# An encoder layer with gated linear attention: the next head's projections and decay gate moved between a head's state and output steps

### What does this kernel compute?

```python
b = jnp.cumsum(logg, axis=2)              # running sum of the decay gate in a chunk
b_last = b[:, :, -1:]
q_in = q * jnp.exp(b)
k_in = k * jnp.exp(-b)
k_out = k * jnp.exp(b_last - b)
scores = jnp.einsum('bnihd,bnjhd->bnhij', q_in, k_in)      # masked afterwards
o_intra = jnp.einsum('bnhij,bnjhv->bnihv', scores, v)
def step(state, xs):
    q_c, k_c, v_c, decay_c = xs
    o_c = jnp.einsum('bihd,bhdv->bihv', q_c, state)
    state = decay_c[..., None] * state + jnp.einsum('bjhd,bjhv->bhdv', k_c, v_c)
    return state, o_c
...
logg_f = jax.nn.log_sigmoid((gf @ w_gate_f + b_gate_f)) / GATE_TAU
ob = rmsnorm(o_f + o_b, gla_norm) * jax.nn.silu(og)
yb = ob @ w_proj_b
```

### Which lines change?

The decay step is cut in four (`soft`, `cumul`, `decay`, `decay2`), and those of the next head are put between the heavy steps of a head, with the next head's value projection spread among them. The gate's weights are loaded at `cumul`. The value tile gets a second buffer in the last head's columns of the output tile. The output gates of heads 0 and 1 move into the last head's stretch and are kept whole; those of heads 2 and 3 go through a ring of four, and the multiplication by the gate is a step of its own (`ob`). The transposes of the outputs come last, spread among the first mixing projections.

```diff
-    def chain(h):
-        r = [S(kind="z", h=h, d=d, s=s) for d in range(2) for s in range(2)] if h else []
-        return r + [S(kind="decay", h=h)]
...
+    steps += [S(kind=k, h=0) for k in ("soft", "cumul", "decay", "decay2")] + proj("qkb", 1)
     for h in range(GH):
-        steps += chain(h)
-        if h:
-            steps += proj("vb", h)
-        if h + 1 < GH:
-            steps += proj("qkb", h + 1)
-        steps += heavy(h)
+        r = heavy(h)
+        if h + 1 < GH:
+            steps += [S(kind="z", h=h + 1, d=d, s=s) for d in range(2) for s in range(2)]
+            r = r[0:3] + [S(kind="soft", h=h + 1)] + r[3:13] + [S(kind="cumul", h=h + 1)] + r[13:25] + [S(kind="decay", h=h + 1)] + r[25:]
+            steps += interleave(r, proj("vb", h + 1))
+            steps.append(S(kind="decay2", h=h + 1))
+            steps += proj("qkb", h + 2) if h + 2 < GH else proj("og", 0)
+        else:
+            steps += interleave(r, proj("og", 1))
     steps.append(S(kind="gstat"))
-    for h in range(GH):
+
+    obT = lambda h: [S(kind="obT", h=h, i=i) for i in range(NT)]
+    for h in (2, 3):
         r = proj("og", h)
-        steps += r[:NT] + [S(kind="obT", h=h, i=i) for i in range(NT)] + r[NT:]
+        for i in range(NT):
+            steps += [r[i], S(kind="ob", h=h, i=i)]
+            if i % 2:
+                steps.append(S(kind="ob", h=0, i=3 * (h - 2) + i // 2))
+        steps += r[NT:]
+    steps += interleave([S(kind="ob", h=1, i=i) for i in range(NT)] + obT(0) + obT(1) + obT(2) + obT(3), proj("ma", 0) + proj("mb", 0))
     for m in range(4):
-        for name in ("ma", "mb", "pa", "pb"):
+        for name in ("ma", "mb", "pa", "pb") if m else ("pa", "pb"):
             steps += proj(name, m)
...
-        vb = at("vb", [P, NT, DV], F32, 154)
+        vb0 = at("vb", [P, NT, DV], F32, 154)
+        vb = [vb0[:, :, :], o_gla[:, :, (GH - 1) * DV:GH * DV]]
+        og_kept = [at("og0", [P, NT, DV], F32, 154), at("og1", [P, NT, DV], F32, 148)]
...
-        sg = at("sg", [P, 2, DV], F32, 188)
+        sg = at("sg", [P, SGR, DV], F32, 203)
...
-                elif s.kind == "comb" or (s.kind == "z" and s.h and s.d == 0 and s.s == 0):
+                elif s.kind == "comb" or (s.kind == "cumul" and s.h + 1 < GH):
```

More of the change, by code:

```diff
@@ L43 @@
 WRING = 3
+SGR = 4
 OVER = 11
@@ L284, in plan @@
     for n, s in enumerate([s for s in steps if s.kind == "o"]):
+        s.seq = n
+    for n, s in enumerate([s for s in steps if s.kind == "ob"]):
         s.seq = n
@@ L864, in _ @@
                                        w_hi[:, g % 2, 0:kb, 0:n].bitcast(F32), ALU.subtract).then_inc(wlo_done, 1)
-                elif s.kind == "comb" or (s.kind == "z" and s.h and s.d == 0 and s.s == 0):
-                    h = s.h or 0
+                elif s.kind == "comb" or (s.kind == "cumul" and s.h + 1 < GH):
+                    h = 0 if s.kind == "comb" else s.h + 1
                     if h == 0:
@@ L1053, in _ @@
                         elif name == "vb":
-                            act.activation(vb[:, s.i, :], src, ACT.Copy).then_inc(act_evac, 1)
+                            act.activation(vb[a % 2][:, s.i, :], src, ACT.Copy).then_inc(act_evac, 1)
                         else:
[L1056 to L1059, removed]
+                            n = NT * (a - 2) + s.i
+                            if a == 1:
+                                need(act, E_, ko, 2 * 2 + 2)
+                            if n >= SGR:
+                                need(act, E_, ob_done, find(kind="ob", h=2 + (n - SGR) // NT, i=(n - SGR) % NT)[0].seq + 1)
+                            act.activation(og_kept[a][:, s.i, :] if a < 2 else sg[:, n % SGR, :], src, ACT.Silu)\
+                               .then_inc(act_evac, 1)
                 elif k == "sc":
@@ L1095, in _ @@
                                    bias=gate_bias[:, s.d, s.h:s.h + 1]).then_inc(act_evac, 1)
-                elif k == "decay":
+                elif k == "soft":
                     h = s.h
@@ L1108, in _ @@
                         act.activation(et[:, d, :], et[:, d, :], ACT.Ln, bias=1.0).then_inc(softplus, 1)
+                elif k == "decay":
+                    h = s.h
                     for d in range(2):
@@ L1113, in _ @@
                         act.activation(dec[:, h % 2, d, :], last, ACT.Exp, scale=1.0 / 16).then_inc(e1, 1)
+                elif k == "decay2":
+                    h = s.h
                     for d in range(2):
@@ L1237, in _ @@
                 k = s.kind
-                if k in ("w", "vst", "norm", "natural", "comb", "mix", "decay", "gstat", "mixT", "norm2", "route", "place"):
+                if k in ("w", "vst", "norm", "natural", "comb", "mix", "soft", "cumul", "decay", "decay2", "ob", "gstat", "mixT", "norm2", "route", "place"):
                     continue
@@ L1339, in _ @@
                     rows = slice(CH * (c % 2), CH * (c % 2) + CH)
-                    ins = pe.matmul(b_[:, 0:DV], kot[rows, s.d * NT + c // 2, :], vb[rows, c // 2, :],
+                    ins = pe.matmul(b_[:, 0:DV], kot[rows, s.d * NT + c // 2, :], vb[s.h % 2][rows, c // 2, :],
                                     start=True, stop=True)
@@ L1361, in _ @@
                             parts.append((half, q_in[:, 1, tok], st[:, 1, nch - 2 - c, :]))
-                    pe.matmul(b_[:, 0:DV], ptg[:, it.seq % 2, :], vb[:, s.i, :], start=True, stop=False,
+                    pe.matmul(b_[:, 0:DV], ptg[:, it.seq % 2, :], vb[s.h % 2][:, s.i, :], start=True, stop=False,
                               skip_group_check=True)
@@ L1367, in _ @@
                 elif k == "obT":
-                    need(pe, E_, ob_done, NT * s.h + s.i + 1)
+                    need(pe, E_, ob_done, find(kind="ob", h=0, i=s.i)[0].seq + 1 if s.h == 0 else GH * NT)
                     for c in range(2):
@@ L1476, in link @@
                 settle()
+            chunks = lambda x: x.rearrange("p (c t) -> p c t", t=CH)
             wide = lambda x, n: x.rearrange("p (i o) -> p i o", o=1).broadcast_to([P, NT, n])
@@ L1480, in _ @@
                 k = s.kind
-                if k == "ts" and s.dest[0] == "og":
-                    h, i = s.dest[1], s.i
+                if k == "ob":
+                    h, i = s.h, s.i
                     x = o_gla[:, i, h * DV:(h + 1) * DV]
                     link(dve.scalar_tensor_tensor(x, x, grstd[:, i, h:h + 1], g_gla[:, :], ALU.mult, ALU.mult))
-                    evac_done(dve, E_, s.job)
-                    dve.tensor_tensor(x, x, sg[:, (NT * h + i) % 2, :], ALU.mult).then_inc(ob_done, 1)
+                    evac_done(dve, E_, find(kind="ts", dest=("og", h), i=i)[0].job)
+                    gate = og_kept[h][:, i, :] if h < 2 else sg[:, (NT * (h - 2) + i) % SGR, :]
+                    dve.tensor_tensor(x, x, gate, ALU.mult).then_inc(ob_done, 1)
                     continue
@@ L1604, in _ @@
                     dve.tensor_tensor(o0, o0, o2, ALU.add).then_inc(oa_done, 1)
-                elif k == "decay":
+                elif k == "cumul":
                     h = s.h
-                    q, kk = qkb[h % 2][:, 0, :], qkb[h % 2][:, 1, :]
-                    chunks = lambda x: x.rearrange("p (c t) -> p c t", t=CH)
                     for d in range(2):
@@ L1615, in _ @@
                         dve.tensor_tensor_scan(x, scan_mask[:, :], x, 0.0, ALU.mult, ALU.add).then_inc(cum, 1)
+                elif k == "decay2":
+                    h = s.h
+                    q, kk = qkb[h % 2][:, 0, :], qkb[h % 2][:, 1, :]
                     for d in range(2):
```

### What did one profiled run look like?

How to read it: one execution, slowest core, us unless ns; L and a number is a source line. 1 busy time by engine, 2 the same in 40 slices (tenths; PEclk the granted TensorE clock), 3 DMA queues, 4 the chain that set the end, 5 groups by cost and what they waited for, 6 DMA issues and landing times. The chain is left out here.

```text
span 1403.8 us, 19830 instructions
## 1 busy us (share of the span) xinstructions
PE 1213.2 (86%) x7936; PEld 1117.4 (80%) x7936; DVE 647.1 (46%) x1075; ACT 575.5 (41%) x929; POOL 445.7 (32%) x196
## 2 busy tenths in 40 slices
PE   5999999988989889999999989951979889888870
PEld 3998898877778678999999989951868788778760
DVE  5003313356534354522022051256567787778756
ACT  6224527335525253321211131241455665666622
POOL 2122020231021111121121151243466666666613
PEclk9999999998999999999999999975989999999985
DMA  7511010342030310212122132172698999999927
GB/s 248 173 61 56 5 38 23 112 123 80 11 91 1 91 46 5 76 38 68 60 68 68 60 134 67 46 262 84 210 308 301 330 343 312 330 336 340 343 93 269
DMA packets 158728, 200.39 MB, mean 143 GB/s; under 512 B 11625, under 2 KB 139773, under 8 KB 158654
## 3 DMA queue, kind: packets, MB, share of 16 engines
q1 hardware_dynamic: 151150, 183.41, 40.0%
q0 software_dynamic: 7504, 15.94, 3.3%
HBM read 179.32 MB, written 34.42 MB: 152 GB/s over the span
## 5 line engine op out<-in xcount | busy, mean ns | idle before, releaser
L863 POOL TENSOR_TENSOR w_lo<-raw,w_hi 128x2048 fp32r<-128x2048 f32 (+2 forms) x37 | 152.7, 4126 | 667.2 <-ACT w_hi L1001 667.1
L1231 PE MATMUL bank<-hT_hi,w_hi 128*128 128x384 f32 (+1 forms) x592 | 202.8, 343 | 4.9 <-DVE hT_lo L1529 4.9
L1232 PE MATMUL bank<-hT_lo,w_hi 128*128 128x384 f32 (+1 forms) x592 | 200.3, 338 | 0.0
L1233 PE MATMUL bank<-hT_hi,w_lo 128*128 128x384 f32 (+1 forms) x592 | 200.2, 338 | 0.0
L922 POOL TENSOR_TENSOR lo_gate<-raw_gate,hi_gate 128x2048 fp32r<-128x2048 f32 x30 | 138.6, 4619 | 117.9 <-ACT hi_gate L990 117.8
L1786 DVE TENSOR_TENSOR lo_up<-raw_up,hi_up 128x2048 fp32r<-128x2048 f32 x31 | 112.3, 3622 | 50.7 <-ACT hi_up L990 50.7
L1231 PE MATMUL bank<-w_hi,hT_hi 128*128 128x256 f32 x432 | 123.0, 285 | 0.0
L1233 PE MATMUL bank<-w_hi,hT_lo 128*128 128x256 f32 x432 | 122.2, 283 | 0.0
L1232 PE MATMUL bank<-w_lo,hT_hi 128*128 128x256 f32 x432 | 122.2, 283 | 0.0
L1231 PEld LDWEIGHTS bank<-hT_hi,w_hi 128*128 128x128 f32 (+1 forms) x592 | 111.5, 188 | 9.4 <-DVE hT_lo L1529 5.1
L1001 ACT ACTIVATE w_hi<-raw 128x2048 fp32r<-128x2048 f32 (+2 forms) x42 | 74.0, 1763 | 103.7 <-PE bank L1233 103.7
(11 more groups left out here) (293 smaller groups left out, 3075.2 us busy)
## 6 DMA issues: line engine op xcount, KB each, us to landing
raw_gate<-in_w_exp_gate SPq DMA_DIRECT2D x32, 1024.0 KB, 7.7
raw_up<-in_w_exp_up SPq DMA_DIRECT2D x32, 1024.0 KB, 10.5
raw_down<-in_w_exp_down SPq DMA_DIRECT2D x32, 1024.0 KB
raw<-in_w_in SPq DMA_DIRECT2D x25, 1024.0 KB, 6.1
y_d<-m_y SPq DMA_DIRECT2D x32, 512.0 KB
y_d<-zeros SPq DMA_DIRECT2D x11, 512.0 KB, 7.3
raw<-in_w_in SPq DMA_DIRECT2D x8, 512.0 KB, 5.9
raw<-in_w_proj_b SPq DMA_DIRECT2D x4, 1024.0 KB, 5.1
```

Source lines behind the costliest of these rows:

```text
L863: pool.tensor_tensor(w_lo[:, g % 2, 0:kb, 0:n], raw[:, g % 2, 0:kb, 0:n], w_hi[:, g % 2, 0:kb, 0:n].bitcast(F32), ALU.subtract).then_inc(w ...
L1231: pe.matmul(out, l_hi, r_hi, start=j == 0, stop=False)
L1232: pe.matmul(out, l_hi, r_lo, start=False, stop=False)
L1233: ins = pe.matmul(out, l_lo, r_hi, start=False, stop=j == n - 1)
```

### How fast was the old version?

| what | value |
|---|---|
| time, median of 3 (lowest to highest) | 1403.01 us (1402.69 to 1403.6) |
| profiled execution: its time, its span | 1405.55 us, 1403.8 us |
| TensorE matmul busy | 1213.2 us (86%) |
| VectorE, ScalarE busy | 647.1 us, 575.5 us |
| mean granted TensorE clock | 0.937 |
| GLA heads in the span | about 310 to 540 us; output gates to 615 us |
| TensorE busy in 540 to 560, 560 to 580, 580 to 600 us | 20.00 us in each |
| granted clock, 345 to 348, 404 to 407, 515 to 518 us | 0.67, 0.67, 0.56 |
| 24 projection matmuls of 256 columns at full clock (299.90 to 302.78 us) | 2.88 us |

### What was expected?

TensorE was taken to bound the stretch, so only its waits could be won: 1403 us, less 9 for waits, plus 3 for switching, less 2 for the clock, gave 1395 us, range 1385 to 1403.

### Did it help?

The edit hardly moved the run time (-0.4%).

| | before | after |
|---|---|---|
| time, median (lowest to highest), 20 runs each on the same chips | 1403.3 us (1396.84 to 1417.19) | 1398.64 us (1393.88 to 1407.03) |
| ratio to before | | 0.996, 95% interval 0.9942 to 0.9979 |
| profiled execution, span | 1403.8 us | 1394.9 us |

The account below looks back on a forecast made before the run.

Parts of the forecast that it names:

- TensorE bounds the stretch, and only its waits can be won: From 540 us on and in the four heads: TensorE's work doesn't change, only waits can be won, at most 21.4 us.
- The wait for the key copies stays at 2.5 us a head: Before the first state updates: TensorE still waits for ScalarE's copies of transposed keys, 10 of 11.3 us kept.
- The masking wait mostly goes, and the running sums are just covered: Before output products: 2.5 of 10.1 us of waits stay; projection steps just cover VectorE's 5.4 us of sums per head.
- The way to a slower kernel that I named: In three heads: running sums uncovered, softplus late, TensorE's banks full; 16 us, so 1411 us; chance of slower 0.11.
- Turns cost 30 times 0.1 us, 3 us: In the heads: TensorE switches between projections and small steps some 30 times more, an estimated 0.1 us each, 3 us lost.
- The clock may give back 2 us: First state updates of three heads: the clock, 0.56 to 0.67 there, may give back 2 us.

### Why was the prediction right on the direction and high on the gain?

The main cause of the outcome: projections placed among a head's small steps cover TensorE's waits, 12.4 us of idle time (22.5 to 10.1 us), and TensorE gives 9.0 us of it back, because the same matmuls take longer; most of that comes from the turns between projections and small steps, at full clock. These are figures of the stage in which the change lies, from TensorE's last transpose of the attention output to its first product on the transposed GLA outputs. The stage fell by 3.4 us, the kernel by 0.4% (1403.3 to 1398.64 us).

That the covering is the gain was shown by putting the projections in one block in front of a head's heavy steps: idle time 38.9 us, kernel 1428.98 us, slower than before. That the spread is the loss was shown by putting them in one block in front of a head's first output product: there TensorE's work at full clock (an estimate: its busy time less half of its busy time in half-clock stretches) was 302 us, as before the change, where the changed kernel needs 310; the stage took 319.9 us. Moving only the output transposes left the stage as it was, 332.7 us against 332.4.

**TensorE bounds the stretch, and only its waits can be won.** Right: it is busy 318 of 328 us after the change. But that its work doesn't change holds for what it computes, not for the time: 309.8 us before, 318.9 after.

**The wait for the key copies stays at 2.5 us a head.** It stays, but is smaller: 2.5 us only in the last head, which has no gate matmuls in front; 6.5 us in all where I kept 10. In the other three, TensorE's 2.84 us of gate matmuls cover more of ScalarE's weight split and gate copies than I allowed. In head 0 the wait was down to 0.78 us, partly because the key transposes took 2.58 us at half clock.

**The masking wait mostly goes, and the running sums are just covered.** Right: 2.9 us against 2.5. The way to a slower kernel that I named, bare running sums, is real but needs the projections away: then the masking waits are 28.1 us.

**Turns cost 30 times 0.1 us, 3 us.** This is the term that was mis-sized, and no row stood behind the 0.1 us. A turn is a change of the kind of step from one TensorE instruction to the next; there are 46 more, not 30. Two kernels without a fall of the clock in the heads, both with one projection step in front of a head's first state update, differ in the other five steps alone: spread, or in one block. The block has 28 turns fewer and saved 5.4 us of busy time, 0.19 us each. At that price the change pays some 9 us; by the estimate of the work at full clock it pays 8 (302 to 310 us). The price isn't the same for every turn: with only the output transposes spread among projections, ten turns more cost nothing. The small steps pay a good part: 160 state-update records took 24.8 us with projections among them and 21.4 us with the projections in a block. What in a turn takes the time stays open.

**The clock may give back 2 us.** This step failed: nothing came back. The sum of (1 - granted clock) over the heads stayed at 5.1 us. Before, a fall to half clock in three heads cost a row of 28 state updates 1.2 us each time (4.96 to 4.98 us, against 3.77 at full clock), 3.6 us. After, two falls cost about 4 us, on key transposes (2.58 us against 1.53) and on projection matmuls (0.213 us from start to start against 0.12). I had written that the wait in front of the state updates stays, and did not ask what would now stand around it. Outside the heads a fall that stands at the stage's start in all kernels lay 1.8 us longer in the stage after the change, which costs some 0.9 us; it begins ahead of the changed code.

With one projection step put between the key transposes and the first state update, the key waits were gone, the clock stayed at full speed from 326 us to the end of the stage, and the stage took 314.4 us, 14.6 less than the changed kernel: 6.4 us of idle time, some 6 us of half clock and 2 to 3 us of work at full clock. That the step keeps the clock up is not shown. With the key waits open behind the key transposes the clock fell in 4 of 12 heads of three kernels, with the waits filled in none of 8 of two; but three of the four falls came during the key transposes, before the wait.

The Trainium skill's page "TensorE: Matmul & The Clock Gate" says in its section "What's actually happening" that the chip sets the clock "based on how busy the PE has been recently". The trace agrees in the last head, where the half clock at 528 us came behind a stretch with 1.09 of 3 us busy. In head 0 it doesn't show as idle time: TensorE was busy in all of the 8.19 us up to the fall at 340.7 us, at the end on gate matmuls and key transposes.

The sum: 12.4 us won, some 8 lost to turns and up to 1 to the half clock, against 3.4 measured. The prediction had 9 won, 3 lost to turns and 2 given back by the clock. It won more than forecast on the waits and lost more on the turns, and the two errors cancel in part: that the time came within 4 us of 1395 is partly luck. The split between turns and clock is good to a microsecond or two only, as each comes from one profile of each kernel. Why the clock falls in some heads and not in others of the same kernel stays open.

### What carries over to other kernels?

A step moved into a wait counts twice: for the wait it fills, and for what it makes dearer. Before spreading dense matmuls among small ones, count the turns, and fill the longest wait first, with a block: one projection step in the key wait and five in a block gave the shortest stage here, 312.8 us. Ask also what will stand around each wait that is left, since a fall of the clock there slows whatever runs in it. If an engine's long serial work (here 5.4 us of running sums) is moved into a tight exchange with TensorE, the cover has to move with it.

### What did the runs show of the hardware?

- A turn between projections and the GLA's small steps cost TensorE 0.19 us on average (5.4 us for 28 turns at full clock). Ten turns more between projections and output transposes cost nothing that shows (work at full clock 301 us against 302).
- The half clock slows small state updates as well as projections: a row of 28 updates took 4.96 us with a fall of 3.4 us in it and 3.77 us without; projection matmuls of 256 columns start every 0.213 us in place of 0.12.
- The clock can fall while TensorE has no wait: it was busy in all of the 8.19 us up to the fall at 340.7 us, at the end on 2.84 us of gate matmuls and on key transposes. Where these two stand in a row, a fall came during the transposes in 3 of 15 heads of five kernels. In one of them, where two kernels can be compared, the fall cost about 3.0 us.
